# Order of requests and stores in the sample group's attention stage of a two-layer decoder

### Which function is being tuned?

```python
def odd_mixer(h, kv_bufs, w_in, rel_bias, sgu_ln_g, sgu_ln_b, sgu_w, sgu_b, w_out):
    z = h @ w_in
    qkv, du, dv = jnp.split(z, (C_QKV, C_QKV + D_WIDTH), axis=-1)
...
    for g, (window, dilation) in enumerate(C_PATTERNS):      # (128,1), (512,4), (2048,16)
        kv_full = jnp.concatenate([kv_bufs[g], kv[:, :, :, g]], axis=1)
        o_g, lse_g = dilated_attn(q[:, :, g], kv_full, offset, window, dilation, bias)
        new_bufs.append(kv_full[:, -min(window, kv_full.shape[1]):])
    oc = ...  # the three results, weighted by softmax over their lse
    vn = layernorm(jax.nn.gelu(dv), sgu_ln_g, sgu_ln_b)
    od = jax.nn.gelu(du) * mixed                             # mixed = causal mix of vn over the chunk
    y = jnp.concatenate([oc, od], axis=-1) @ w_out
    return y, new_bufs, vn
...
    x = x + rmsnorm(y, p['norm_post_mix'][layer])
```

### What was edited?

SyncE's program for this stage becomes a function of its own. Sequence 0 is asked for after the loads that O6 and O0 bring, ahead of those of O1, O2 and O4. The new rows get a third staging buffer, so each of the three cache outputs has its own, and VectorE no longer waits for an earlier store. Their stores come one set after each of the requests for sequences 1, 2 and 3, where they came before the request for sequence 1. VectorE does the border at the start of the stage, as prompt stages do, where it did it after the new rows' attention.

```diff
+            third = Arena(nc, A.end - 2080, A.end)
+            B.kvs.append(third.buf("od_S_kvs2", [128, 512]))
...
+def kv_staging(N, kind, g, n):
+    return N.od[kind].kvs[n if kind == "S" else staged(kind, g, n) % 2]
+
+
+def sp_odd_sample(N, sp, place):
+    B, dr = N.od["S"], N.dram
+    for n in ("O6", "O0"):
+        sp_load_w(N, sp, WNUM[place, n])
+    sp.wait_ge(N["pe_odd"], ("y", "P", 3, "odd", 1, 7))
+    for n in range(2):
+        sp.wait_ge(N["st_kv%d" % n], last_staged("P", 3, n))
+    sp_cache(N, sp, 0)
+    for n in ("O1", "O2", "O4"):
+        sp_load_w(N, sp, WNUM[place, n])
+    sp.wait_ge(N["dve_odd"], ("vn", "S", 0, 0))
+    sp.e.dma_start(out=dr["s_sgu_v"], in_=B.gv[:, 0, :]).then_inc(*N["st_vn"].up(0, 16))
+    for n in ("O3", "O5"):
+        sp_load_w(N, sp, WNUM[place, n])
+    for b in range(1, 16):
+        sp_cache(N, sp, b)
+        if b <= 3:
+            sp_new_rows(N, sp, b - 1)
+    for n in ("OO0", "OO1"):
+        sp_load_w(N, sp, WNUM[place, n])
...
 def sp_odd(N, sp, kind, g):
-    for n in ("O6", "O0", "O1", "O2", "O4"):
+    if kind == "S":
+        sp_odd_sample(N, sp, place)
+        return
+    for n in ("O6", "O0", "O1", "O2", "O4", "O3", "O5"):
         sp_load_w(N, sp, WNUM[place, n])
-    if kind == "S":
-        sp.wait_ge(N["pe_odd"], ("y", "P", 3, "odd", 1, 7))
...
-        sp_cache(N, sp, 0)
...
-            for b in range(16):
-                sp.e.dma_start(out=pv[b, W - 8:W, :], in_=st[8 * b:8 * b + 8, :]).then_inc(*sig.up(i if b == 15 else (i, b), 16))
-    if kind == "S":
-        for b in range(1, 16):
-            sp_cache(N, sp, b)
...
-    if isP:
-        dve_border(N, dve, stage_before(place))
+    dve_border(N, dve, stage_before(place))
...
     if not isP:
-        dve_border(N, dve, stage_before(place))
         dve_cache(N, dve)
...
-            if i >= 2:
+            if i >= 2 and kind == "P":
```

More of the change, by code:

```diff
@@ L2057, in pair_table, with sp_new_rows @@
     return N.tabs[:, 2 if tile[2] == g else 3, :] if tile[0] == "1" else N.tabs[:, 4 + g - tile[2], :]
+def kv_staging(N, kind, g, n):
[20 more added lines that the diff above has]
+        sp_load_w(N, sp, WNUM[place, n])
+def sp_new_rows(N, sp, n):
+    B, i, W = N.od["S"], staged("S", 0, n), (128, 512, 2048)[n]
+    sig, pv = N["st_kv%d" % (i % 2)], N.dram[("s_kv128", "s_kv512", "s_kv2048")[n]]
+    sp.wait_ge(N["dve_odd"], ("kvs", i))
+    for b in range(16):
+        sp.e.dma_start(out=pv[b, W - 8:W, :], in_=B.kvs[n][8 * b:8 * b + 8, :]).then_inc(*sig.up(i if b == 15 else (i, b), 16))
 def sp_odd(N, sp, kind, g):
@@ L2062, in sp_odd @@
     B, dr = N.od[kind], N.dram
-    for n in ("O6", "O0", "O1", "O2", "O4"):
+    if kind == "S":
+        sp_odd_sample(N, sp, place)
+        return
+    for n in ("O6", "O0", "O1", "O2", "O4", "O3", "O5"):
         sp_load_w(N, sp, WNUM[place, n])
-    if kind == "S":
-        sp.wait_ge(N["pe_odd"], ("y", "P", 3, "odd", 1, 7))
-        for n in range(2):
-            sp.wait_ge(N["st_kv%d" % n], last_staged("P", 3, n))
-        sp_cache(N, sp, 0)
[L2070 to L2075, removed]
-        if kind == "S":
[L2077 to L2081, removed]
-            for b in range(16):
-                sp.e.dma_start(out=pv[b, W - 8:W, :], in_=st[8 * b:8 * b + 8, :]).then_inc(*sig.up(i if b == 15 else (i, b), 16))
-    if kind == "S":
-        for b in range(1, 16):
-            sp_cache(N, sp, b)
     for n in ("OO0", "OO1"):
@@ L2339, in act_kv_tiles @@
             act.wait_ge(N["dve_odd"], ("kvs", i))
-            st, sig = N.od[kind].kvs[i % 2], N["st_kv%d" % (i % 2)]
+            st, sig = kv_staging(N, kind, g, n), N["st_kv%d" % (i % 2)]
             if kind == "P" and n < 4:
@@ L2506, in dve_kv_tiles @@
             dve.wait_ge(N["pe_odd"], key)
-            if i >= 2:
+            if i >= 2 and kind == "P":
                 dve.wait_ge(N["st_kv%d" % (i % 2)], i - 2)
                 dve.wait_ge(N["act_odd"], ("v",) + tile_of_staging(i - 2))
-            dve.e.tensor_copy(out=N.od[kind].kvs[i % 2][:], in_=N.bank(key)[:, 0:512]).then_inc(*N.frees(key, "dve_odd", ("kvs", i)))
+            dve.e.tensor_copy(out=kv_staging(N, kind, g, n)[:], in_=N.bank(key)[:, 0:512]).then_inc(*N.frees(key, "dve_odd", ("kvs", i)))
 def tile_of_staging(i):
```

### What did one profiled run look like?

The page is one execution under the profiler, slowest core; times in us unless marked ns, Lnnn a source line. Parts: engine busy times, 40 slices in busy tenths (PEclk is TensorE's granted clock), DMA queues, the critical chain, the costliest instruction groups (busy, mean ns, idle before and its releaser), DMA issues.

```text
span 2711.6 us, 41943 instructions; the slowest of 8 cores (2696.2 to 2711.6 us)
## 1 busy us (share of the span) xinstructions
PE 2080.6 (77%) x12969; PEld 1105.4 (41%) x12969; DVE 1615.8 (60%) x2809; ACT 1357.9 (50%) x2713; POOL 510.3 (19%) x917
## 2 busy tenths in 40 slices
PE   3857829999777998995865369997968457699985
PEld 2323303444444444442322134445635346644454
DVE  1674916866355958386574878666454234295944
ACT  2454516766444757545544167556434222285843
POOL 3010001323000313111010013223011046431421
PEclk9968859999888999996986579998888655599997
DMA  9999982599972556566292347676596999766876
GB/s 148 172 135 148 136 95 95 154 198 203 179 113 78 166 165 221 190 162 146 94 180 55 120 131 228 204 213 240 161 188 141 198 300 327 256 208 217 230 202 205
DMA packets 136692, 474.77 MB, mean 175 GB/s; under 512 B 16051, under 2 KB 77789, under 8 KB 103043
## 3 DMA queue, kind: packets, MB, share of 16 engines
q1 hardware_dynamic: 70427, 314.74, 37.5%
q0 software_dynamic: 63024, 151.83, 32.2%
q10 hardware_dynamic: 3024, 5.51, 0.8%
HBM read 501.31 MB, written 156.33 MB: 243 GB/s over the span
## 4 chain that ended last, share of the span: by engine, by line
PE 41%; DVE 18%; DMA 17%; issue 11%; SPq 5%; ACT 4%; POOL 1%; another core or an unknown queue 1%; DVEq 1%; ACTq 0%; POOLq 0%
PE ps L1135 15%; PE ps L1793 10%; DVE ffn_P_c0t L1939 5%; DMA wslot<-wsc 4%; DMA od_S_cst<-c 4%; PE ps L1153 4%; PE ps L1400 2%; DVE ffn_P_act L1948 2%; DMA tile<-xp 2%; DVE yT_P L1090 2%; DMA wsc<-w_in_even 2%; DMA y_p<-tile 1%; DVE hT L1054 1%; PE ps L999 1%; DMA p_kv<-od_P_kvs 1%
## 5 line engine op out<-in xcount | busy, mean ns | idle before, releaser
L1135 PE MATMUL ps<-hT,wslot 128*128 128x512 bf16 (+1 forms) x4760 | 915.7, 355 | 87.1 <-DMA wslot<-wsc 32.8
L1135 PEld LDWEIGHTS ps<-hT,wslot 128*128 128x128 bf16 x4760 | 441.7, 101 | 548.7 <-issue 113.9
L1902 ACT ACTIVATE ffn_P_c0t<-ps,ffnp 128x512 f32<-128x512 f32 x352 | 277.4, 788 | 90.0 <-DVE ffn_P_act L1948 89.8
L1793 PE MATMUL ps<-ffn_P_act,wslot 128*128 128x512 bf16 x1408 | 319.1, 383 | 0.2
L1942 DVE SCALAR_TENSOR_TENSOR ffn_P_c0t<-ffn_P_up,ffnp,ffn_P_c0t 128x512 f32<-128x512 f32 x352 | 264.4, 751 | 37.7 <-DVE ffn_P_c0t L1939 1.4
L1939 DVE SCALAR_TENSOR_TENSOR ffn_P_c0t<-ffn_P_up,ffnp,ffn_P_c0t 128x512 f32<-128x512 f32 x352 | 262.3, 745 | 5.6 <-ACT ffn_P_c0t L1902 4.1
L1090 DVE TENSOR_TENSOR yT_P<-yT_P,rstd_post 128x512 f32<-128x512 f32 x128 | 86.4, 685 | 293.9 <-ACT rstd_post L1040 293.9
L1578 DVE SCALAR_TENSOR_TENSOR ev_P_cc<-ev_P_ub,cbp,ev_P_cc 128x512 f32<-128x512 f32 x360 | 246.2, 742 | 0.5
L1899 ACT COPY ffn_P_up<-ps 128x512 f32<-128x512 f32 x352 | 206.6, 587 | 7.8 <-PE ps L1135 7.7
L1793 PEld LDWEIGHTS ps<-ffn_P_act,wslot 128*128 128x128 bf16 x1408 | 138.6, 99 | 170.0 <-issue 9.6
L1750 POOL COPY ffn_P_up<-hal 128x4 f32<-128x4 f32 x176 | 87.9, 499 | 523.4 <-ACT sq L1167 365.7
(11 more groups left out here) (337 smaller groups left out, 2875.3 us busy)
## 6 DMA issues: line engine op xcount, KB each, us to landing
wslot<-wsc SPq DMA_DIRECT2D x205, 1024.0 KB, 7.5
s_kv<-c POOLq DMA_DIRECT2D x128, 510.0 KB, 9.5
od_S_cst<-c SPq DMA_DIRECT2D x48, 1024.0 KB, 7.9
wsc<-w_up POOLq DMA_DIRECT2D x20, 1024.0 KB, 129.7
s_kv<-c POOLq DMA_DIRECT2D x32, 504.0 KB, 9.4
wslot<-wsc SPq DMA_DIRECT2D x20, 768.0 KB, 8.0
wslot<-wsc SPq DMA_DIRECT2D x25, 512.0 KB, 6.4
wsc<-w_down POOLq DMA_DIRECT2D x8, 1024.0 KB, 155.8
```

The source lines that it names most:

```text
L1135: mm = pe.e.matmul(ps[0:M, 0:T], lhsT=w[:, k, col0:col0 + M], rhs=N.hT[:, k, 0:T], start=(k == 0), stop=(k == 7))
L1793: mm = pe.e.matmul(N.down[o][:, 0:T], lhsT=w[:, j - k0, oc * 128:(oc + 1) * 128], rhs=B.act[:, j, :], start=(j == 0), stop=(j == 21))
L1902: act.e.activation(out=cd, in_=psv, func=AF.Identity, bias=N.ffnp[:, ch, prow + 3:prow + 4], scale=N.ffnp[:, ch, prow + 2:prow + 3]).then_inc(
```

### How fast was the old version?

| | us |
|---|---|
| median of 3 runs | 2701.19 (2697.39 to 2714.74) |
| profiled execution | 2713.16 |
| its span, slowest core | 2711.6 |
| its cores | 2696.2 to 2711.6 |

### What was expected?

The prediction took the DMA stream of cached sequences to bound the sample group's odd stage, so the request for sequence 1 counts. Its terms, -14 + 5.5, gave about -8.5 us: 2693 us, range 2681 to 2704.

### Did it help?

About level: a run takes 0.3% less time than it did.

Set beside the kernel before on the same chip, the changed kernel takes 0.997 of its time (95% interval 0.9957 to 0.9983): 8.1 us of 2703.1 us less, between 4.6 and 11.6 us. Its median is 2697.74 us; the medians, unlike the ratio, hold every run, also those in which one die had a lower granted clock; without these, the slowest core was one with an odd number in 25 of 36 runs of the kernel before and in 7 of 14 of the changed one.

A forecast was written before the change was run, and what follows sets the result against it.

The forecast's parts named there:

- What bounds the stage: Sample group's odd stage: once cached sequences stream, DMA engines pace it, 94% busy at 327 GB/s, about 10.4 us per sequence.
- took the shift whole: Stage after the sample group's odd stage: bound by TensorE, it was to inherit the whole time shift, about -8.5 us.
- The request 14 us sooner: Odd sample stage, SyncE: sequence 1 asked for near 2175 us instead of 2190, behind the last input weights; some 14 us gained.
- slower case: Odd sample stage: sequence 0 delays weights by 10 us, leaving 4 of the gain; stores push requests 17 us; 2714 us.
- The stores give back 5.5 us: After sequences 1, 2 and 3, issuing stores on SyncE was to lose 2 us three times, 5 to 6 us.
- a gap of 3.6: SyncE's free time between requests, 2208.72 to 2212.31 us, into which each set of sixteen stores, 5.7 us, had to fit.
- The border "inside this same gain": Odd sample stage: VectorE's border moves into idle VectorE time, its benefit inside the 14 us, not on top of it.
- The sum: Odd sample stage: -14 us for the earlier request plus 5.5 us given back by the stores, about -8.5 us.

### Why was the prediction right in time and direction, and where its steps were not?

The change makes the kernel faster by 0.3% (ratio 0.997, 0.9957 to 0.9983; 8.1 us of 2703.1). The forecast was 2693 us with 2681 to 2704 as its range, 8 us less than before. The median came out at 2697.74 us. The direction was reasoned; that the size came so near is in part luck, as the terms were read on one core, number 2, and there the main one missed.

**The main cause.** The 48 small stores no longer stand ahead of the request for the second cached sequence. Before, it went out 22.8 us after the first of them. Now it goes out 55.0 us after the end of the prompt group's last stage (mean of eight cores), 12.8 us sooner than before (67.8 us), and the DMA engines are idle in the sample group's odd stage for 26.1 us where they were for 34.6. Their busy time in it, 209.7 to 215.1 us in eight kernels, moves by nearly as much as the effect, so the idle time gives the direction rather than the size. The stage shrinks from 246.4 to 240.2 us, nearly all of it on the odd cores (252.6 to 241.7; even ones 240.1 to 238.6). With the stores alone put back ahead of that request the stage took 246.4 us again, and the kernel 0.9991 of the time before (0.9977 to 1.0005, which the change's interval overlaps, so the stage shows this cause more clearly than the time).

**What bounds the stage.** That the stream of cached sequences is paced by the DMA engines held: from the fourth request to the fifteenth they are 95 to 97% busy at 318 to 327 GB/s in every kernel. And the stage behind took the shift whole: from the end of this stage to the end of the kernel it is 338.0 us before and 335.7 after, and 335.8 to 338.5 us in the six variants.

**The request 14 us sooner.** Measured 12.8 us in the mean, but by luck. The term was worked out on core 2: the last two input weights there about 43 us after the prompt stage (2172 us of the span), the request at 46 (2175), where it had been at 61. Measured on that core, TensorE starts on those weights at 48.8 us, where it had at 39.9, and the request goes out at 53.3, 7.8 us sooner. On the four even cores the weights came 9.3 us later, nearly the full 10 us that it named only in its slower case, and the request only 6.9 us sooner. On the four odd cores, which the prediction didn't look at, the weights came 3.9 us later and the request 18.7 us sooner (73.9 to 55.2): there the stores had held it longer, 8.2 us for sixteen against 5.8, and the DMA engines had been idle for 14.6 us ahead of it against 8.1. The way to it was told right in kind: sequence 0 fills idle time, the last two input weights arrive later. But it counted early request and moved stores as one gain. With sequence 0 asked for as late as before, sequence 1 still went out at 54.4 us, yet the stage took 244.4 us, with the DMA engines idle for 29.7 us. With the stores put back ahead of sequence 1 and sequence 0 still early, nothing of the early request showed in the stage (246.4 us).

**The stores give back 5.5 us.** The size was near: from the request for sequence 1 to the end of the stage the changed kernel takes 185.1 us, the same kernel without these stores 179.6, though its time, 0.9964 of the time before, can't be told from the change's 0.997. The mechanism was wrong. It was to be SyncE's issuing, 5.7 us into a gap of 3.6. With SyncE the issuing does hold the next request: sixteen stores took 6.3 us on even cores and 8.5 on odd ones, and on the slowest core the request followed the second and the third set at once. But with the same stores issued by ScalarE the stretch from the second sequence's request to the last one's stayed at 155.1 us (155.3 with SyncE, 149.2 without the stores). So moving the issuing away saves nothing. What remains is their 0.79 MB on engines that were already full: with ScalarE issuing, GpSimd, whose casts release the requests, waited for the DMA in 25.3 of 25.6 us on one core, and the engines' busy time was 215.1 us (214.1 with SyncE) against 211.4 without the stores. That difference is little more than its uncertainty (1.2 to 1.3 us each), so how the 5.5 us divide into transfer time and gaps stays open. Ahead of the stream the engines had room: they were idle for 11.4 us there before, yet 48 stores in that place cost the whole gain, as they held up the request. The Trainium skill, DMA: Bandwidth & Descriptors, section "Issuing engines are not separate DMA queues", says that starting DMAs from several engines only saves issue time, as they share the same 16 DMA engines; the unchanged 155.1 us agree. The section "Rules for kernel authors" on the same page of the Trainium skill calls transfers under 64 KB mostly overhead; these are 16 KB. At the stream's 323 GB/s the 0.79 MB would be 2.4 us, an estimate, so the 5.5 us leave room for such overhead, but no run here isolates it.

**The border "inside this same gain".** This step failed. It was taken as off the path in either place. That was so before, when sequence 1 came late. Once it comes 13 us sooner (mean of eight cores), a late border stands ahead of VectorE's copies of the first sequence's keys. With the border alone put back behind the new rows' attention, the casts of the next sequence waited 4.29 and 3.03 us for TensorE on one core, the first three rounds took 41.7 us instead of 38.0, and the stage 243.1. So the early border is worth nothing alone (with both orders put back and the border early the kernel took 1.0021 of the time before, 0.9995 to 1.0048) and about 3 us of the stage beside the new order (uncertain by 1.6).

**The sum.** Forecast -14 + 5.5, so -8.5 us. In the stage: -12.8 to the request, +5.8 for the next three rounds, +0.8 for the eleven behind them, -0.1 at the end, in all -6.2 us (246.4 to 240.2), uncertain by about 3 as the difference of two means; the timed runs have -8.1. These are means over two kinds of cores, -1.4 us in the stage on the even ones and -11.0 on the odd ones, so that the sum came out near its forecast is no proof of its terms. It also named a slower case, 2714 us, with the weights held up by 10 us and the rounds by 17. Its first half came nearly whole on the even cores (the last input weights 9.3 us later; 6.6 in the mean of all), its second didn't: the rounds with the stores took 5.8 us more, not 17.

### What carries over to other kernels?

Where a stage's transfers fill the DMA engines, add up their idle time over the stage and ask of each reordering whether it lowers that sum; a request that goes out sooner is worth only what idle time it removes. Obstacles in a row (stores ahead of the next request, a late first request, a long VectorE job ahead of the first evacuations) each look free while another one holds, so judge them against the new order, not the old. Small stores cost in either place tried: ahead of the next request they held it up (22.8 us for 48), behind it they met full DMA engines (5.5 us), and giving them to another engine's queue didn't make them cheaper. Read the terms of a sum on more than one core: here the core that was read stood for only half of the eight.

### What did the runs show of the hardware that was not expected?

- A 16 KB store takes longer to issue on the odd cores than on the even ones, in every kernel here that has these stores. Before, sixteen took SyncE 8.2 us on cores 1, 3, 5 and 7 and 5.8 us on cores 0, 2, 4 and 6; sixteen others of that size in an earlier stage, near 1500 us, took 8.1 to 8.4 and 5.4 to 6.4. Issued by ScalarE, fifteen took 7.8 to 8.9 and 5.9 to 7.9 us. No run shows why. The place matters less: behind the requests, where the DMA engines are fuller, sixteen took 8.5 and 6.3 us.
- VectorE's border and GpSimd's casts slow each other. With the border late, its instructions went from 0.69 and 0.75 us to 1.73 us while GpSimd cast, and the cast of 128x1280 elements from 1.25 to 1.77 us; the whole border took 15.3 us, against 10.2 us on the slowest core of the changed kernel (2121.60 to 2131.80), where GpSimd casts nothing at that time. The Trainium skill, SBUF — State Buffer, section "Who interferes with whom", says that a VectorE instruction with two inputs from SBUF contends with a GpSimd instruction that reads SBUF. Both border operations read two such tiles, and these times agree.
